# Latent attention: who scales the keys of a step, and who applies the queries' norm weights

## The chip, the cores and the metric

The kernel runs on one core of one Trainium2 chip. The metric is the device time of one execution in microseconds (us). TensorE does matrix products and transposes into PSUM, VectorE and ScalarE do elementwise work and can read PSUM, GpSimd does elementwise work on SBUF only in this kernel, SyncE issues the DMAs. Each engine works through its own program in order, and engines wait for each other by semaphores.

## The reference, cut to what matters

The network has two layers over 1024 latent tokens and 256 context tokens. The change lies in the second layer's mixer, latent attention with 8 heads. Per head, queries and keys have 192 columns: 128 plain ones and 64 rotary ones. Each token's row is RMS-normalised over all 192 columns, weighted, and its last 64 columns are rotated by position:

```
q = to_heads(rms_norm(c_q, q_a_g) @ w_uq, MLA_HEADS)
kv = to_heads(rms_norm(c_kv, kv_a_g) @ w_ukv, MLA_HEADS)
k_nope, v = kv[..., :MLA_NOPE], kv[..., MLA_NOPE:]
k = jnp.concatenate([k_nope, k_pe], axis=-1)       # k_pe is the same for all heads
q = rms_norm(q, qk_g_q)
k = rms_norm(k, qk_g_k)
# then the last 64 columns of q and k are rotated, softmax(q k^T * scale) @ v
```

## The kernel before

Function `latent_attention` makes, for each head, 8 query tiles and 10 key tiles of 128 tokens. Each is a **step** (class `Heads`, list `steps`), 144 in all. Three buffers `taken` (640 columns) pass a step on:

- TensorE `place(s)` (L2557) first transposes step s-2 (L2565; two 128-column blocks of `taken`), then multiplies step s into a PSUM bank (L2574 for queries, L2580 for keys). The transposes wait for semaphore `chain`, the product for the copy of the step before out of the bank (`out_set`).
- VectorE `take(s)` (L2868) copies the product and the transposed blocks from PSUM to `taken[:, s % 3]`.
- ScalarE `place(s)` (L2721) casts the values of step s-2 (L2727, keys only) and its transposed blocks (L2729), and takes the sum of squares of step s (L2735).
- GpSimd `step(s)` (L3017) waits for that sum. For keys: mean (L3027), columns times the norm weights `gq` (L3029), power -1/2 (L3031), columns times that root (L3034), the shared rotary columns `kbase` times the root, written twice (L3035). For queries: mean (L3039), root (L3042), rotary columns times their weights (L3044), then the rotation (L2995, L2997 twice, L3003).
- VectorE `low(s)` (L2870) subtracts the casts from the values of step s-2 (L2878 and L2880 for keys, L2883 and L2885 for queries); it waits for ScalarE's cast.

The work around it is laid out by hand in **slots**. Head 0 is made while the latents are projected (loop over `hd.first`, then `hd.tail`). From head 1 on a slot holds at most one step of the next head (`hd.beside`) beside the attention of the present one: per head 6 query steps, 10 key steps, the first 2 query steps of the head after, then 2 slots without a step. In a slot TensorE does `turn` (L2603, transposes probabilities, one key tile of four query tiles), `place`, one or two `score` pieces (L2590), and `sums` of the tile before (L2614). `turn` waits until VectorE's `low_p` of the tile before has read the bank. VectorE does, in this order: `highest` (L2898, row maximum of 1280 scores, in 2 of 5 slots) with L2902, `inverse` (L2909, 2 of 5 slots), `low_p` (L2893), `take`, `low`. ScalarE does `high_p` (L2742), exponentials (L2751), normalisation (L2757), then `place`. Slots with step and attention together are those of heads 2 to 7 and the last part of head 1; the slots of head 1 before have steps and scores alone.

From head 1 on all steps use one PSUM bank, so `place(s+1)` waits for `take(s)`.

Of the kernel before, what the change touches and what calls it, by code (L numbers as in the profile page):

```python
# [25 lines left out]
ALU = mybir.AluOpType  # L26
# [3 lines left out]
P = 128  # L30
# [29 lines left out]
NOPE = 128  # L60
# [2224 lines left out]
class Heads:  # L2285
# [13 lines left out]
    def __init__(self):  # L2299
        self.steps = [(kind, 0, t) for t in self.ORDER for kind in "kq" if kind == "k" or t < XT]  # L2300
        for h in range(1, AH):
            self.steps += [("q", h, t) for t in range(XT)] + [("k", h, t) for t in range(NT)]
        self.chained, n = [], 0
        for kind, _, _ in self.steps:
            n += 5 if kind == "k" else 7
            self.chained.append(n)

        at = {step[:1] + step[2:]: s for s, step in enumerate(self.steps) if step[1] == 0}
        self.first = [(at.get(("q", self.ORDER[p - 2])) if p >= 2 else None,
                       at.get(("k", self.ORDER[p - 1])) if 1 <= p <= NT else None) for p in range(NT + 2)]  # L2310
        self.tail = [self.OF_HEAD + n for n in range(self.LAG)]
        self.beside, self.up, self.pieces, self.maxed, self.scaled = {}, {}, {}, {}, {}
        for h in range(1, AH):
            for i in range(self.OF_HEAD):
                self.beside[2 * KEYT * (h - 1) - self.AHEAD + i] = self.OF_HEAD * h + self.LAG + i
            if h + 1 < AH:
                self.up[2 * KEYT * h - self.AHEAD - 1] = h + 1
        for i in range(AH * XT // 2):
            a, at = 2 * i, 5 * i - self.AHEAD
            for n, pieces in enumerate(([(a, 0)], [(a, 1)], [(a, 2), (a + 1, 0)], [(a + 1, 1)], [(a + 1, 2)])):  # L2320
                self.pieces[at + n] = pieces
            for m, done in ((a, at + 2), (a + 1, at + 4)):
                self.maxed[done + 1], self.scaled[done + 2] = m, m
# [13 lines left out]

    def make(self, s):
        return s if s < len(self.steps) else None

    def last(self, kind, h):

# [3 lines left out]
def latent_attention(nc, io, g):  # L2346
# [4 lines left out]
    with ExitStack() as st:  # L2351
# [3 lines left out]
        def ringed(name, shape, first):  # L2355
# [43 lines left out]
        taken = tile("taken", [P, 3, 640])  # L2399
        gq, gk = tile("gq", [P, QKD]), tile("gk", [P, QKD])  # L2400
        pe_in = [tile(f"pe_in{b}", [P, ROPE]) for b in range(2)]
        kpg, qpg, ta, tb = (tile(n, [P, ROPE]) for n in ("kpg", "qpg", "ta", "tb"))
        ssq, ms, rstd = ([tile(f"{n}{b}", [P, 1]) for b in range(2)] for n in ("ssq", "ms", "rstd"))
        lss, lms, lrs = (tile(n, [P, 2]) for n in ("lss", "lms", "lrs"))
        pss, pse = tile("pss", [P, NT]), tile("pse", [P, NT])
# [13 lines left out]
        based = sem("based")  # L2419
        uq_in = sem.pair("uq_in")  # L2420
        ukv_in, kvh_set, kvl_set = sem("ukv_in"), sem("kvh_set"), sem("kvl_set")
        made, out_set, sq_set, chain, hi_set, lo_set = (sem(n) for n in (
            "made", "out_set", "sq_set", "chain", "hi_set", "lo_set"))
        scored, max_raw, max_set, exp_set, inv_set, normed = (sem(n) for n in (
            "scored", "max_raw", "max_set", "exp_set", "inv_set", "normed"))
        turned, ph_set, pl_set, summed, o_set = (sem(n) for n in ("turned", "ph_set", "pl_set", "summed", "o_set"))
# [38 lines left out]
        with nc.Block() as block:  # L2465
# [61 lines left out]
            def _(pe):  # L2527
# [29 lines left out]
                def place(s):  # L2557
                    before = s - 1 if bank(s) == bank(s - 1) else s - 2
                    if before >= 0:
                        pe.wait_ge(out_set, before + 1)  # L2560
                    turn, make = hd.turn(s), hd.make(s)
                    if turn is not None:
                        pe.wait_ge(chain, hd.chained[turn])
                        for m, c0 in enumerate((first_col(turn), 512)):
                            last = nc.tensor.transpose(g.psum[:, bank(s), 256 + m * P:256 + (m + 1) * P],  # L2565
                                                       taken[:, turn % 3, c0:c0 + P], g.ident[:, :])
                    if make is not None:
                        kind, h, t = hd.steps[make]
                        if h == 0:
                            pe.wait_ge(c_set, order.index(t) + 1)  # L2570
                        if kind == "q":
                            pe.wait_ge(uq_in[h % 2], 16 * (h // 2 + 1))
                            for k in range(4):
                                last = nc.tensor.matmul(g.psum[:, bank(s), 64:256], cq[:, t, cols(k)], uq[h % 2][:, k, :],  # L2574
                                                        start=(k == 0), stop=(k == 3))
                        else:
                            pe.wait_ge(kvl_set, h + 1)
                            for k in range(2):
                                for n, (a, w) in enumerate(((ckh, ukvh), (ckh, ukvl), (ckl, ukvh))):
                                    last = nc.tensor.matmul(g.psum[:, bank(s), 0:256], a[:, t, cols(k)], w[:, k, :],  # L2580
                                                            start=(k == 0 and n == 0), stop=(k == 1 and n == 2))
                    last.then_inc(made, 1)
# [234 lines left out]
            def _(dve):  # L2817
# [41 lines left out]
                def take(s):  # L2859

                    turn, make = hd.turn(s), hd.make(s)
                    dve.wait_ge(made, s + 1)
                    if s >= 3:
                        dve.wait_ge(hi_set, s - 2)
                        if hd.steps[s - 3][0] == "k":
                            dve.wait_ge(lo_set, s - 2)
                    c = slice(256 if make is None else first_col(make), 256 if turn is None else 512)
                    nc.vector.tensor_copy(taken[:, s % 3, c], g.psum[:, bank(s), c]).then_inc(out_set, 1)  # L2868

                def low(s):  # L2870
                    turn = hd.turn(s)
# [58 lines left out]
                for p in range(NT + 2):  # L2930
                    if 1 <= p <= NT:
                        latent_norm(p - 1)
                    if 1 <= p < NT - 1:
                        low_h(p + 1)
                    if 1 <= p < NT - 2:
                        scale(p + 2)
                    if 1 <= p <= NT:
                        low_c(p - 1)
                    if p == 0:
                        low_up(0)  # L2940
                    for s in hd.first[p]:
                        if s is not None:
                            take(s)
                            low(s)
                low_up(1)
                for s in hd.tail:
                    take(s)
                    low(s)

                for slot in hd.SLOTS:  # L2950
# [5 lines left out]
                    if tile is not None:  # L2956
                        low_p(tile)
                    if slot in hd.beside:
                        take(hd.beside[slot])
                        low(hd.beside[slot])  # L2960
                    if slot in hd.up:
# [3 lines left out]
            def _(pool):  # L2965
# [51 lines left out]
                def step(make):  # L3017
# [2 lines left out]
                    kind, h, t = hd.steps[make]  # L3020
                    b = make % 3
                    n = hd.chained[make - 1] if make else 0
                    keys, pe, twice = taken[:, b, 0:NOPE], taken[:, b, 192:256], taken[:, b, 512:640]
                    pool.wait_ge(sq_set, make + 1)
                    settle(pool, g)
                    if kind == "k":
                        nc.gpsimd.tensor_scalar(hm[:, b:b + 1], ss[:, b:b + 1], pse[:, t:t + 1], 1.0 / QKD,  # L3027
                                                ALU.add, ALU.mult).then_inc(chain, 1)
                        nc.gpsimd.tensor_tensor(keys, keys, gq[:, 0:NOPE], ALU.mult).then_inc(chain, 1)  # L3029
                        pool.wait_ge(chain, n + 1)  # L3030
                        nc.gpsimd.tensor_tensor(hr[:, b:b + 1], hm[:, b:b + 1], g.mhalf[:, 0:1], ALU.pow).then_inc(chain, 1)  # L3031
                        pool.wait_ge(chain, n + 3)
                        settle(pool, g)
                        nc.gpsimd.tensor_scalar(keys, keys, hr[:, b:b + 1], None, ALU.mult).then_inc(chain, 1)  # L3034
                        nc.gpsimd.tensor_scalar(twice.rearrange("p (c n) -> p c n", c=2),  # L3035
                                                kbase[:, t, :].unsqueeze(1).to_broadcast([P, 2, ROPE]), hr[:, b:b + 1], None,
                                                ALU.mult).then_inc(chain, 1)
                    else:
                        nc.gpsimd.tensor_scalar(hm[:, b:b + 1], ss[:, b:b + 1], 1.0 / QKD, EPS,  # L3039
                                                ALU.mult, ALU.add).then_inc(chain, 1)  # L3040
                        pool.wait_ge(chain, n + 1)
                        nc.gpsimd.tensor_tensor(hrq[h % 2][:, t:t + 1], hm[:, b:b + 1], g.mhalf[:, 0:1],  # L3042
                                                ALU.pow).then_inc(chain, 1)
                        nc.gpsimd.tensor_tensor(qpg[:, :], pe, gq[:, NOPE:], ALU.mult).then_inc(chain, 1)  # L3044
                        pool.wait_ge(chain, n + 3)
                        rope(chain, n + 3, twice, qpg[:, :], t)

                root(0)
                root(1)
# [182 lines left out]
```

## Time and profile before

| what | us |
|---|---|
| time, median of 3 runs (lowest, highest) | 3046.19 (3045.0, 3051.21) |
| the profiled execution, its own time | 3043.5 |
| its span, first to last instruction | 3041.7 |
| TensorE products busy | 2825.2 (93%) |
| VectorE busy | 2121.7 (70%) |
| ScalarE busy | 1590.6 (52%) |
| GpSimd busy | 718.8 (24%) |

All times in the trace count from the start of the span. Latent attention takes about 1580 to 2300: head 0 is made from 1630 to 1750, head 1 up to 1815, and the heads 2 to 7 follow every 70.4 us. TensorE's granted clock is given as a share of full speed.

### The profile page before, as it was taken

To read this page: it belongs to the slowest core of one execution; us is meant where nothing else is said; L and a number is where in the kernel's file an instruction comes from. 1 tells how busy PE (TensorE), PEld (TensorE's weight loads), DVE (VectorE), ACT (ScalarE), POOL (GpSimd) and SP (SyncE) were. 2 spreads that over 40 slices of the span, in tenths; PEclk is the share of its full clock that TensorE was granted. 3 is DMA by queue.
4 is the path that set the end of the run, shared out by engine and by line. 5 is a ranking of instruction groups with operands and counts; after the bars stand their busy time and mean duration, and the time that the engine had idled before them with its cause. 6 is when DMAs were issued, how large, how long until landed. Compare 5 with 4: busy or idle time off the path is not lost. (4 is left out here: it accounts for less than half of the span.)

```text
span 3041.7 us, 47827 instructions
## 1 busy us (share of the span) xinstructions
PE 2825.2 (93%) x16934; PEld 2260.7 (74%) x16934; DVE 2121.7 (70%) x2557; ACT 1590.6 (52%) x2304; POOL 718.8 (24%) x1238
## 2 busy tenths in 40 slices
PE   7999997689699999999988889999998949999998
PEld 4767886668377777777767878888886738888887
DVE  4577944745777777677755467777765589999997
ACT  3212215633255555555544456766674237777775
POOL 1000002600112122121116766556520001111111
PEclk9999998989799999999998999999999979999999
DMA  6366315445888788787861000000012489999995
GB/s 244 132 208 215 124 55 207 152 163 201 312 338 295 291 295 302 301 297 289 291 225 57 12 17 17 17 20 17 8 68 105 151 330 387 397 388 394 398 398 185
DMA packets 129984, 631.45 MB, mean 208 GB/s; under 512 B 15057, under 2 KB 29521, under 8 KB 71090
## 3 DMA queue, kind: packets, MB, share of 16 engines
q1 hardware_dynamic: 117554, 591.87, 51.0%
q0 software_dynamic: 12288, 37.75, 5.0%
q8 instruction: 81, 1.33, 0.2%
q14 instruction: 61, 0.50, 0.1%
HBM read 563.41 MB, written 66.16 MB: 207 GB/s over the span
## 5 line engine op out<-in xcount | busy, mean ns | idle before, releaser
L2204 DVE TENSOR_TENSOR parts<-ring,parts 128x2048 fp32r<-128x2048 f32 x382 | 872.7, 2290 | 200.7 <-ACT parts L2134 196.1
L2134 ACT CAST parts<-ring 128x2048 fp32r<-128x2048 f32 x376 | 713.0, 1904 | 209.3 <-PE psum L2099 205.9
L2099 PE MATMUL psum<-parts,ex_xh 128*128 128x512 f32 x2048 | 636.5, 392 | 0.7 <-DVE ex_xl L2218 0.7
L2099 PEld LDWEIGHTS psum<-parts,ex_xh 128*128 128x128 f32 x2048 | 380.7, 188 | 84.6 <-issue 7.2
L2099 PE MATMUL psum<-parts,ex_xl 128*128 128x512 f32 x1024 | 399.5, 390 | 0.0
L2099 PE MATMUL psum<-parts,ex_hh 128*128 128x512 f32 x1024 | 326.5, 400 | 0.0
L481 PE MATMUL psum<-fr_whi,fr_hh 128*128 128x512 f32 x560 | 223.4, 401 | 5.3 <-DVE fr_hl L666 2.5
L2099 PEld LDWEIGHTS psum<-parts,ex_xl 128*128 128x128 f32 x1024 | 192.2, 188 | 41.0
L481 PE MATMUL psum<-fr_whi,fr_hl 128*128 128x512 f32 x560 | 218.8, 393 | 0.0
L481 PE MATMUL psum<-fr_wlo,fr_hh 128*128 128x512 f32 x560 | 217.8, 391 | 0.0
L2099 PEld LDWEIGHTS psum<-parts,ex_hh 128*128 128x128 f32 x1024 | 184.4, 188 | 43.0 <-issue 7.2
L2099 PE MATMUL psum<-parts,ex_hl 128*128 128x512 f32 x512 | 200.8, 392 | 0.0
L1336 PE MATMUL psum<-parts,mo_mix_high 128*128 128x512 f32 x576 | 187.5, 407 | 4.6 <-DVE mo_mix_low L1468 4.5
L727 DVE SCALAR_TENSOR_TENSOR conv_y<-conv_u,fr_taps,conv_y 128x1295 f32<-128x1295 f32 x120 | 179.9, 1560 | 0.0
L2002 POOL DMA_INDIRECT x_d<-ex_yc,idx_s x16 | 25.7, 1606 | 604.9 <-DVE ex_yc L2246 604.9
L2002 POOL DMA_INDIRECT out_x<-ring,idx_x x16 | 52.3, 3272 | 477.8 <-DVE ring L2239 477.8
L2590 PE MATMUL psum<-la_kh,la_qh 128*128 128x512 f32 (+1 forms) x384 | 146.3, 385 | 0.2
L2893 DVE TENSOR_TENSOR la_pTl<-psum,la_pTh 128x512 fp32r<-128x512 f32 x160 | 110.1, 688 | 48.2 <-ACT la_pTh L2742 43.9
L2590 PE MATMUL psum<-la_kl,la_qh 128*128 128x512 f32 (+1 forms) x384 | 136.6, 356 | 0.0
L1336 PEld LDWEIGHTS psum<-parts,mo_mix_high 128*128 128x128 f32 x576 | 105.7, 192 | 29.0 <-DVE mo_mix_low L1468 5.0
L2868 DVE COPY la_taken<-psum 128x448 f32<-128x448 f32 (+2 forms) x146 | 94.5, 647 | 45.8 <-PE psum L2580 27.8
L481 PEld LDWEIGHTS psum<-fr_whi,fr_hh 128*128 128x128 f32 x560 | 105.8, 189 | 26.3 <-DVE fr_hl L666 2.7
(325 smaller groups left out, 5511.3 us busy)
## 6 DMA issues: line engine op xcount, KB each, us to landing
ring<-in_moe_w SPq DMA_DIRECT2D x384, 1024.0 KB, 8.6
fr_raw<-in_mod_w SPq DMA_DIRECT2D x24, 1024.0 KB, 5.2
rec_d<-fr_work SPq DMA_DIRECT2D x72, 256.0 KB, 2.6
fr_raw<-in_ev_w_in SPq DMA_DIRECT2D x14, 1024.0 KB, 6.1
rest_w<-in_mod_w SPq DMA_DIRECT2D x12, 1024.0 KB, 17.7
ring<-rec_d SPq DMA_DIRECT2D x10, 1024.0 KB, 15.3
h_d<-ring SPq DMA_DIRECT2D x18, 512.0 KB, 3.0
fr_arena<-in_mod_w SPq DMA_DIRECT2D x8, 1024.0 KB, 12.2
```

The source lines that it names most:

```text
L481: last = nc.tensor.matmul(g.psum[:, bank(s), :], pairs[n][0][t][:, 4 * b + k, :], pairs[n][1][m % 3][:, k, :], start=(b == 0 and i == 0), ...
L727: nc.vector.scalar_tensor_tensor(conv.y[:, j, :], us, w, conv.y[:, j, :], ALU.mult, ALU.add).then_inc(conv_set[j], 1)
L1336: last = nc.tensor.matmul(g.psum[:, 1 + 2 * a.b + c, :], x_part[a.b][:, k * P:(k + 1) * P], w_part[:, k, c * BANK:(c + 1) * BANK], start=( ...
L2002: pool.indirect_dma_start(dst, bass.IndirectOffsetOnAxis(ap=idx[:, e:e + 1], axis=0), src[:, :], None, compute_op=ALU.add).then_inc(done, 16)
L2099: last = nc.tensor.matmul(g.psum[:, 2 + i % 2, :], x[:, 4 * b + k, :], w[n][:, k, :], start=(b == 0 and k == 0 and first == 0), stop=(b == ...
L2134: nc.scalar.copy(whi[m % RING][:, :, :], slot(i)[:, 4 * b:4 * b + 4, :]).then_inc(hi_set, 1)
L2204: nc.vector.tensor_tensor(wlo[n][:, :, :], slot(i)[:, 4 * b:4 * b + 4, :], whi[n][:, :, :].bitcast(F32), ALU.subtract).then_inc(lo_set, 1)
L2590: last = nc.tensor.matmul(score_bank(n, c), q, k[s][:, m, k0:k1], start=(i == 0), stop=(i == len(products) - 1))
L2868: nc.vector.tensor_copy(taken[:, s % 3, c], g.psum[:, bank(s), c]).then_inc(out_set, 1)
L2893: nc.vector.tensor_tensor(pTl[tile % 2][:, :], g.psum[:, turn_bank(tile), :], pTh[tile % 2][:, :].bitcast(F32), ALU.subtract).then_inc(pl_ ...
```

## The change

For keys, GpSimd keeps the mean and the root only. The other three multiplications become two on VectorE: a new function `scale_keys(s)` multiplies the 128 columns by the root and by the weights in one instruction, and the rotary columns by the root in another. It waits for the root, and it is called in each slot just ahead of `take(s+1)`. TensorE's transposes of a key step wait for a new semaphore `k_scaled`. For queries, VectorE multiplies the 64 rotary columns by their weights in an instruction of its own ahead of the copy in `take`; GpSimd rotates first and takes mean and root afterwards, and from head 1 on TensorE waits for the rotation alone.

```diff
-            n += 5 if kind == "k" else 7
+            n += 2 if kind == "k" else 6
...
-                        pe.wait_ge(chain, hd.chained[turn])
+                        kind, h, t = hd.steps[turn]
+                        if kind == "k":
+                            pe.wait_ge(k_scaled, hd.keys(turn))
+                        else:
+                            pe.wait_ge(chain, hd.chained[turn] - (2 if h else 0))
...
+                    if make is not None and hd.steps[make][0] == "q":
+                        nc.vector.tensor_tensor(taken[:, s % 3, 512:512 + ROPE], g.psum[:, bank(s), 192:256],
+                                                gq[:, NOPE:], ALU.mult)
                     nc.vector.tensor_copy(taken[:, s % 3, c], g.psum[:, bank(s), c]).then_inc(out_set, 1)
+
+                def scale_keys(s):
+                    if s < 0 or s >= len(hd.steps) or hd.steps[s][0] != "k":
+                        return
+                    t, b = hd.steps[s][2], s % 3
+                    keys, twice = taken[:, b, 0:NOPE], taken[:, b, 512:640]
+                    dve.wait_ge(chain, hd.chained[s])
+                    nc.vector.scalar_tensor_tensor(keys, keys, hr[:, b:b + 1], gq[:, 0:NOPE], ALU.mult, ALU.mult)
+                    nc.vector.tensor_scalar(twice.rearrange("p (c n) -> p c n", c=2),
+                                            kbase[:, t, :].unsqueeze(1).to_broadcast([P, 2, ROPE]), hr[:, b:b + 1], None,
+                                            ALU.mult).then_inc(k_scaled, 1)
...
                     if slot in hd.beside:
+                        scale_keys(hd.beside[slot] - 1)
                         take(hd.beside[slot])
                         low(hd.beside[slot])
...
-                        nc.gpsimd.tensor_tensor(keys, keys, gq[:, 0:NOPE], ALU.mult).then_inc(chain, 1)
                         pool.wait_ge(chain, n + 1)
                         nc.gpsimd.tensor_tensor(hr[:, b:b + 1], hm[:, b:b + 1], g.mhalf[:, 0:1], ALU.pow).then_inc(chain, 1)
-                        pool.wait_ge(chain, n + 3)
-                        settle(pool, g)
-                        nc.gpsimd.tensor_scalar(keys, keys, hr[:, b:b + 1], None, ALU.mult).then_inc(chain, 1)
-                        nc.gpsimd.tensor_scalar(twice.rearrange("p (c n) -> p c n", c=2),
-                                                kbase[:, t, :].unsqueeze(1).to_broadcast([P, 2, ROPE]), hr[:, b:b + 1], None,
-                                                ALU.mult).then_inc(chain, 1)
                     else:
+                        rope(chain, n, twice, twice[:, 0:ROPE], t)
                         nc.gpsimd.tensor_scalar(hm[:, b:b + 1], ss[:, b:b + 1], 1.0 / QKD, EPS,
                                                 ALU.mult, ALU.add).then_inc(chain, 1)
-                        pool.wait_ge(chain, n + 1)
+                        pool.wait_ge(chain, n + 5)
                         nc.gpsimd.tensor_tensor(hrq[h % 2][:, t:t + 1], hm[:, b:b + 1], g.mhalf[:, 0:1],
                                                 ALU.pow).then_inc(chain, 1)
-                        nc.gpsimd.tensor_tensor(qpg[:, :], pe, gq[:, NOPE:], ALU.mult).then_inc(chain, 1)
-                        pool.wait_ge(chain, n + 3)
-                        rope(chain, n + 3, twice, qpg[:, :], t)
```

The calls of `scale_keys(s - 1)` ahead of `take(s)` stand in the loops over `hd.first` and `hd.tail` too.

## Rows read from the trace of the kernel before

**Rows 1.** Windows of the attention: stretch, its length, busy us (instructions), granted clock, DMA.
```profile
1600.00:1800.00 200.00, 168.17 (x955) 149.48 (x954) 105.09 (x176) 86.81 (x262) 133.05 (x306) 0.92 0.08 24
1800.00:2200.00 400.00, 392.74 (x2379) 340.56 (x2378) 283.82 (x563) 278.14 (x627) 238.93 (x606) 1.00 0.05 17
```
**Rows 2.** Waits of TensorE, 1580 to 1800: waiter, released by, us total, times, longest.
```profile
PE psum L2565 <- POOL la_taken L3003: 10.2, 5, 3.4
PE psum L2565 <- POOL la_taken L3035: 8.9, 4, 4.4
```
**Rows 3.** Waits of TensorE, 1800 to 2240.
```profile
PE psum L2565 <- POOL la_taken L3035: 9.2, 20, 1.1
```
**Rows 4.** GpSimd's groups by form, 1640 to 2240: count, busy us, mean ns, idle before.
```profile
L3034 POOL TENSOR_SCALAR la_taken<-la_taken,ring 128x128 f32<-128x128 f32 x80 | 49.1, 613 | 16.9 <-POOL ring L3031 16.9
L3035 POOL TENSOR_SCALAR la_taken<-la_kbase,ring 128x128 f32<-128x128 f32 x80 | 48.9, 611 | 0.0
L3031 POOL TENSOR_TENSOR ring<-ring,mhalf 128x1 f32<-128x1 f32 x79 | 44.4, 562 | 0.0
L3029 POOL TENSOR_TENSOR la_taken<-la_taken,la_gq 128x128 f32<-128x128 f32 x79 | 36.1, 457 | 0.0
L3042 POOL TENSOR_TENSOR ring<-ring,mhalf 128x1 f32<-128x1 f32 x64 | 35.4, 552 | 5.3
L3044 POOL TENSOR_TENSOR la_qpg<-la_taken,la_gq 128x64 f32<-128x64 f32 x64 | 20.6, 322 | 0.0
```
**Rows 5.** VectorE's timeline in key steps of head 2: start us, us, instruction [idle before].
```profile
1845.83 0.69 DVE L2893 TENSOR_TENSOR la_pTl<-psum,la_pTh 128x512 fp32r<-128x512 f32 x1 [0.59 <-ACT la_pTh L2742]
...
1860.56 0.68 DVE L2868 COPY la_taken<-psum 128x512 f32<-128x512 f32 x1
1861.91 0.29 DVE L2878 TENSOR_TENSOR la_vl<-la_taken,la_vh 128x128 fp32r<-128x128 f32 x1 [0.67 <-ACT la_kh L2729]
1862.12 0.42 DVE L2880 TENSOR_TENSOR la_kl<-la_taken,la_kh 128x256 fp32r<-128x256 f32 x1
1862.68 0.69 DVE L2893 TENSOR_TENSOR la_pTl<-psum,la_pTh 128x512 fp32r<-128x512 f32 x1
1863.59 0.69 DVE L2868 COPY la_taken<-psum 128x512 f32<-128x512 f32 x1 [0.21 <-PE psum L2580]
...
1865.50 1.48 DVE L2898 TENSOR_REDUCE ring<-psum 128x1 f32<-128x1280 f32 x1
...
1867.74 0.68 DVE L2868 COPY la_taken<-psum 128x512 f32<-128x512 f32 x1
```
**Rows 6.** Groups of one run of key steps (head 2), 1844 to 1878.9, VectorE and TensorE.
```profile
L2893 DVE TENSOR_TENSOR la_pTl<-psum,la_pTh 128x512 fp32r<-128x512 f32 x10 | 6.9, 687 | 1.6 <-ACT la_pTh L2742 1.3
...
L2565 PE MATMUL psum<-ident,la_taken 128*128 128x128 f32 x20 | 4.0, 280 | 1.2 <-POOL la_taken L3035 1.2
```
**Rows 7.** The end of that run: the copy of its last key step, and the transposes behind it.
```profile
1875.31 0.68 DVE L2868 COPY la_taken<-psum 128x512 f32<-128x512 f32 x1
1876.05 0.44 PE L2565 MATMUL psum<-ident,la_taken 128*128 128x128 f32 x2
```
**Rows 8.** The plain key step above (rows 5) on ScalarE and GpSimd, and TensorE's transposes.
```profile
1862.00 0.19 ACT L2735 ACTIVATION_READ_ACCUMULATOR ring<-la_taken 128x1 f32 x1
1862.38 0.29 POOL L3027 TENSOR_SCALAR ring<-ring,la_pse 128x1 f32<-128x1 f32 x1
1862.43 0.41 PE L2565 MATMUL psum<-ident,la_taken 128*128 128x128 f32 x2 [0.52 <-POOL la_taken L3035]
```
**Rows 9.** VectorE's groups by form, whole span: prices of the added operations.
```profile
L967 DVE SCALAR_TENSOR_TENSOR re_state<-re_state,re_decay,psum 128x128 f32<-128x128 f32 x72 | 20.1, 339 | 0.2 <-PE psum L893 0.2
L2902 DVE TENSOR_SCALAR ring<-ring 128x1 f32<-128x1 f32 x64 | 13.7, 214 | 2.3
```
**Rows 10.** TensorE's longest waits for GpSimd in head 0 and in head 1.
```profile
1641.44 0.48 PE L2565 MATMUL psum<-ident,la_taken 128*128 128x128 f32 x2 [4.41 <-POOL la_taken L3035]
1785.46 0.66 PE L2565 MATMUL psum<-ident,la_taken 128*128 128x128 f32 x2 [2.73 <-POOL la_taken L3035]
```

More of the change, by code:

```diff
@@ L2339, in make, with keys @@
         return s if s < len(self.steps) else None
+    def keys(self, s):
+        return sum(1 for kind, _, _ in self.steps[:s + 1] if kind == "k")
     def last(self, kind, h):
@@ L2401, in latent_attention @@
         pe_in = [tile(f"pe_in{b}", [P, ROPE]) for b in range(2)]
-        kpg, qpg, ta, tb = (tile(n, [P, ROPE]) for n in ("kpg", "qpg", "ta", "tb"))
+        kpg, ta, tb = (tile(n, [P, ROPE]) for n in ("kpg", "ta", "tb"))
         ssq, ms, rstd = ([tile(f"{n}{b}", [P, 1]) for b in range(2)] for n in ("ssq", "ms", "rstd"))
@@ L2421, in latent_attention @@
         ukv_in, kvh_set, kvl_set = sem("ukv_in"), sem("kvh_set"), sem("kvl_set")
-        made, out_set, sq_set, chain, hi_set, lo_set = (sem(n) for n in (
-            "made", "out_set", "sq_set", "chain", "hi_set", "lo_set"))
+        made, out_set, sq_set, chain, k_scaled, hi_set, lo_set = (sem(n) for n in (
+            "made", "out_set", "sq_set", "chain", "k_scaled", "hi_set", "lo_set"))
         scored, max_raw, max_set, exp_set, inv_set, normed = (sem(n) for n in (
@@ L2942, in _ @@
                         if s is not None:
+                            scale_keys(s - 1)
                             take(s)
@@ L2946, in _ @@
                 for s in hd.tail:
+                    scale_keys(s - 1)
                     take(s)
@@ L3022, in step @@
                     n = hd.chained[make - 1] if make else 0
-                    keys, pe, twice = taken[:, b, 0:NOPE], taken[:, b, 192:256], taken[:, b, 512:640]
+                    twice = taken[:, b, 512:640]
                     pool.wait_ge(sq_set, make + 1)
```

## The prediction

> **What bounds the kernel now.** I read the windows first. In the attention's steady part, heads 2 to 7, TensorE is busy 392.7 of 400 us at a granted clock of 1.00; in the 200 us ahead of it, where heads 0 and 1 are made, it is busy 168.2 of 200 at 0.92 [rows 1]. So at most 7 us can be won in those 400, and more only ahead of them. The view of waits names what the change aims at: TensorE's transposes of a finished step wait for GpSimd, 10.2 us behind query steps and 8.9 us behind key steps before 1800 [rows 2], 9.2 us in 20 short waits after it [rows 3]. The groups by form say why: the key chain on GpSimd is 457 + 562 + 613 + 611 ns long, with a mean ahead of it [rows 4].
>
> Then I read VectorE in time order, as the change gives it work, and there the picture turns. The shares of the page (VectorE 70%) hide that in a run of key steps VectorE works as a closed ring. A plain slot goes: copy of the step, then 0.67 us without work until ScalarE has cast the values just copied, two subtractions, the subtraction of the probabilities, and the next copy; in two of five slots a row maximum of 1.48 us stands in it too [rows 5]. From copy to copy that is 3.03 us in the plain slot shown and 4.15 in the one with a maximum. The 0.67 us is a wait for its own result, so it is no room for other work. The run's only spare time on VectorE is the idle ahead of the probabilities and of the copy: 1.6 us ahead of the probabilities [rows 6] and one gap of 0.21 ahead of a copy [rows 5], in ten slots; 0.59 of it, at 1845.83 [rows 5], lies in the run's first slot, ahead of any scaling, so 1.2 us are usable. And at the run's end TensorE has no slack to VectorE: the copy of the last key step starts at 1875.31 and lasts 0.68, and the transposes that need its bank start at 1876.05, 0.06 us behind [rows 7]. So at the end of each run VectorE sets the pace, not GpSimd. The six heads repeat this run every 70.4 us.
>
> **The change part by part.** *Keys off GpSimd.* The chain loses 457 + 613 + 611 ns on GpSimd [rows 4]. In steady heads TensorE waited for it 1.2 us in a run [rows 6]; what is late next there is the copy, since the next product waits for it through the one bank. Mean and root remain: the square's sum is read at 1862.00 + 0.19, GpSimd starts 0.19 later [rows 8], and with 0.29 + 0.08 between + 0.56 the root is there at about 1863.3, just as VectorE has issued the subtraction at 1862.68 (+0.61). So the new wait adds next to nothing in a plain slot, and nothing in one with a maximum.
>
> *Two multiplications on VectorE, ahead of the next copy.* The trace has no such pair. The nearest row to the first is a scalar-tensor-tensor of 128x128 at 339 ns [rows 9]; neighbours overlap by 0.08 us (1861.91 + 0.29 against 1862.12 in [rows 5]), so it holds the engine 0.26. The second lies between a one-column multiplication by a pointer at 214 ns [rows 9] and a two-input one of 128 columns at 0.29 [rows 5]; I take 0.30, less 0.08, 0.22. The pair is 0.48 us. Bounds: 0.26, two one-column operations that overlap (2 x 0.13), and 0.66, both end to end with a little wait (0.34 + 0.32). I take 0.48, as its first term has a row of its own shape. Behind the pair are queued the copy, ScalarE's casts (which start on it), VectorE's subtractions, the next maximum and the next probabilities; TensorE waits for the copy and for the probabilities.
>
> *Sum for a steady head.* Ten key steps are scaled: 10 x 0.48 = 4.8 us, less the 1.2 that VectorE had idle: its ring ends 3.6 us later. The copy at 1875.31 has nine scalings ahead of it: 4.3 less 1.1, so 3.2 later, and with only 0.06 us of slack the transposes go with it. TensorE had two pauses under 0.2 us right behind, which go; 3.0 us stay. It can't win them back, as the next slots hold 98% work. The 1.2 us of waits for GpSimd are inside this figure: TensorE now stands there for the copy instead. Six heads: +18.0 us. At the bounds: 9 x 0.26 - 1.1 = 1.2, so +1.0 a head and +6; 9 x 0.66 - 1.1 = 4.8, so +4.6 a head and +28.
>
> *Queries.* VectorE gets a product of 64 columns from PSUM. The copy of 448 columns takes 0.61 in the same timeline and that of 512 0.68, so a column is 1.1 ns and the new operation about 0.2, of which 0.13 holds the engine; at least 0, at most 0.3. In steady heads the query slots have VectorE idle for more than that and TensorE is the bound: 0, and 0.1 a head if the cover is gone. The chain ahead of the transposes loses mean, root and weights (552 + 322 ns for the last two, 1.2 us with the mean and the gaps) from head 1 on, and 0.4 us in head 0, where TensorE still waits for all of it [rows 4].
>
> *Head 0.* The longest wait is at 1641.44, 4.41 us [rows 10]. The root is there 1.7 us earlier than the scaled keys were, VectorE then takes 0.48: 1.3 us won. The stretch behind it is TensorE's own work or chains that move along with it.
>
> *Head 1.* Its query steps have no attention beside them. Of the five waits for the rotation that make the 10.2 us [rows 2], two are for head 0's last query steps, where 0.4 us goes off each, and three for head 1's, where 1.2 goes off; with steps that came 3.0 apart, about 3.5 us are won by the first key step. Then the run of key steps loses again: per step 0.48, less idle, so by the end of the run about 0.3 us are lost in all, where the 8.9 us of waits for keys are replaced by waits for the copy. I count +0.3, between -3 (nothing given back) and +2 (at 0.66 a step).
>
> Sum: +18.0 - 1.3 + 0.3 = +17 us on the profiled execution's 3043.5, that is 3060.5. The median of the runs lies 2.7 above that execution, so 3063. What follows the attention (last projection, experts) waits for its end and moves as a whole.
>
> **The rivals.** *Faster.* VectorE has room, and the waits for GpSimd were the bound: 10.2 + 8.9 + 9.2 = 28.3 us go [rows 2, 3], less some 6 that stay in head 0 behind mean and root: -22 us, 3024. It decides at the point where the ring absorbs the pair: 10 x c = 1.2, c = 0.12 us. One one-column multiplication alone holds VectorE 0.13 [rows 9]; so this speaks against it, and for it only the size of the waits. Chance 0.07.
> The Trainium skill, page GPSIMD Engine Reference, section 4.1 Engine selection, sends elementwise multiplication on a tile to VectorE, GpSimd being about twice slower with two inputs. By that rule the change gains, as this rival says. The trace agrees on the price of one operation (457 ns on GpSimd [rows 4], 0.29 us on VectorE for the same 128 columns [rows 5]) and not on the place: the cheaper engine is the one that ends last in the run.
>
> *No change.* The pair costs near its lower bound (0.26) and head 1 keeps 3 us: +6 - 1.3 - 3, about +2, 3048 on the median. For it: the second multiplication has one tensor input and may be quicker than I take it. Against it: the first has a row at 339 ns. Chance 0.14.
>
> *TensorE's clock falls as well.* The new stands are of about 1 us, several in a run. Before, the transposes behind a wait of 2.73 us took 0.66 [rows 10] against 0.44 at the full level [rows 7], which is half as long again: the granted level had dropped. If the mean granted clock of the steady part fell to 0.97, its 393 us of work would last 12 us longer: 3075. Against it: 20 waits of up to 1.1 us left it at 1.00 [rows 1, 3]. Chance 0.12.
>
> **How the numbers follow.** Forecast 3063, chance 0.67; its own range by the bounds of the pair is 3051 to 3075 (+6 to +28 for the heads, -1.3 for head 0, head 1 with them). The clock adds the upper end, 3077, no change the lower: 3048 takes in half of it. Outside are faster and half of no change. About 0.2%, 6 us, is what a measurement of this kernel can tell from no change: faster 0.07, within 0.14, slower 0.79.
>
> **What the profile would show.** Right: in heads 2 to 7 the copies of a key run lie some 0.45 us further apart, a head lasts 73.4 us instead of 70.4, TensorE's busy share there falls from 98% to some 94%, and its waits name VectorE's copy (L2868) or the subtraction of the probabilities (L2893) where they named GpSimd. GpSimd's busy time falls by some 1.7 us a key step. The query steps of head 1 come about 2.6 us apart instead of 3.0, and its key steps with waits for the copy. Wrong: heads of 70.4 us or less, key copies at the old distance, or a pair well below 0.4 us. If a head is longer but the granted clock is below 1.00, the third rival holds. If TensorE waits on for the keys' chain in every slot, then the root comes later than I worked out, and the price is the wait and not the pair.

## The result, and the profile after

| what | before | after |
|---|---|---|
| time, median (lowest to highest, runs), us | 3047.89 (3045.0 to 3051.21, 5) | 3063.02 (3061.22 to 3068.56, 5) |
| ratio, 95% interval | | 1.0055 (1.0044 to 1.0066) |
| the profiled execution: own time, span, us | 3043.5, 3041.7 | 3068.56, 3066.8 |
| GpSimd busy, us | 718.8 | 571.5 |
| VectorE busy, us | 2121.7 | 2164.3 |

The change is slower, by 15.1 us in the medians. Of the 25.1 us between the two spans, 7.2 arise ahead of all that the change touches: the first step's copy starts at 1637.94, where it started at 1630.71. From there to the last copy of the attention the trace loses 17.8 us. Below, "early" and "late" are counted from that first copy, in starts of VectorE's copies.

Windows of the kernel after, in the columns of [rows 1]:

```profile
1600.00:1800.00 200.00, 168.10 (x965) 149.25 (x964) 116.43 (x219) 88.92 (x261) 104.45 (x239) 0.93 0.11 36
1800.00:2200.00 400.00, 379.85 (x2272) 323.32 (x2271) 301.10 (x692) 270.21 (x606) 128.40 (x366) 1.00 0.05 16
```

In the steady part TensorE is busy 95% where it was 98%, at the same clock of 1.00, and GpSimd has half the work. TensorE's waits there, 1800 to 2260 (for before: [rows 3]):

```profile
PE psum L2573 <- DVE la_taken L2879: 13.1, 34, 0.4
PE psum L2611 <- DVE la_pTl L2915: 9.5, 20, 1.2
PE psum L2598 <- ACT ring L2759: 0.9, 6, 0.2
```

GpSimd is gone from the list. In its place stand VectorE's copy (L2879, before L2868) and its subtraction of the probabilities (L2915, before L2893): 22.6 us in place of 9.2. VectorE's timeline, in the slots of [rows 5] and at the end of the run and of the next one:

```profile
1867.65 0.69 DVE L2915 TENSOR_TENSOR la_pTl<-psum,la_pTh 128x512 fp32r<-128x512 f32 x1
1868.30 0.35 DVE L2887 SCALAR_TENSOR_TENSOR la_taken<-la_taken,ring,la_gq 128x128 f32<-128x128 f32 x1
1868.57 0.28 DVE L2888 TENSOR_SCALAR la_taken<-la_kbase,ring 128x128 f32<-128x128 f32 x1
1868.77 0.68 DVE L2879 COPY la_taken<-psum 128x512 f32<-128x512 f32 x1
1870.12 0.29 DVE L2900 TENSOR_TENSOR la_vl<-la_taken,la_vh 128x128 fp32r<-128x128 f32 x1 [0.67 <-ACT la_kh L2737]
...
1871.55 0.35 DVE L2887 SCALAR_TENSOR_TENSOR la_taken<-la_taken,ring,la_gq 128x128 f32<-128x128 f32 x1
1871.82 0.28 DVE L2888 TENSOR_SCALAR la_taken<-la_kbase,ring 128x128 f32<-128x128 f32 x1
1872.01 0.68 DVE L2879 COPY la_taken<-psum 128x512 f32<-128x512 f32 x1
1873.91 1.48 DVE L2920 TENSOR_REDUCE ring<-psum 128x1 f32<-128x1280 f32 x1
...
1876.62 0.68 DVE L2879 COPY la_taken<-psum 128x512 f32<-128x512 f32 x1
...
1884.90 0.68 DVE L2879 COPY la_taken<-psum 128x512 f32<-128x512 f32 x1
...
1958.41 0.68 DVE L2879 COPY la_taken<-psum 128x512 f32<-128x512 f32 x1
```

The pair holds VectorE from 1871.55 to 1872.01, 0.46 us, and nothing is idle around it; the 0.67 us ahead of L2900 stand as before. The copies lie 3.24 and 4.61 us apart, where they lay 3.03 and 4.15 apart [rows 5]: the slot with a maximum takes the whole pair, the plain one swallows its idle time of 0.21 us ahead of the copy first. The last key copies of two heads (1884.90, 1958.41) are 73.5 us apart instead of 70.4.

The waits of its transposes of steps from 1580 to 1800 are these (for before: [rows 2]):

```profile
PE psum L2573 <- POOL ring L3061: 6.2, 2, 3.2
PE psum L2573 <- DVE la_taken L2879: 5.6, 5, 1.9
PE psum L2573 <- DVE la_taken L2888: 3.2, 1, 3.2
PE psum L2573 <- POOL la_taken L3028: 1.5, 2, 0.8
```

L3061 is the queries' root, which the change puts last in the chain; in head 0 TensorE still waits for it. The timeline of all engines at the end of head 0 (two copies, the transposes that wait for their steps, and the products behind):

```profile
1742.88 0.61 DVE L2879 COPY la_taken<-psum 128x448 f32<-128x448 f32 x1
...
1746.81 0.41 PE L2573 MATMUL psum<-ident,la_taken 128*128 128x128 f32 x2 [3.17 <-POOL ring L3061]
1747.05 1.47 PE L2582 MATMUL psum<-ring,la_cq 128*128 128x192 f32 x8
...
1748.70 0.61 DVE L2879 COPY la_taken<-psum 128x448 f32<-128x448 f32 x1
...
1750.56 0.91 POOL L3022 TENSOR_TENSOR la_tb<-la_taken,la_cs 128x32 f32<-128x32 f32 x2
...
1753.06 0.66 PE L2573 MATMUL psum<-ident,la_taken 128*128 128x128 f32 x2 [3.02 <-POOL ring L3061]
1753.52 2.59 PE L2582 MATMUL psum<-ring,la_cq 128*128 128x192 f32 x8
```

### The profile page after: what moved, and what is told of

The parts are those of the page before. It is cut to its first block and busy times, and to the rows that moved or that the text cites. A ratio compares the mean times of both kernels' runs of the same rounds, so it can differ in the third digit from the quotient of the medians.

```text
span 3066.8 us, 47661 instructions
## 1 busy us (share of the span) xinstructions
PE 2836.3 (92%) x16934; PEld 2260.9 (74%) x16934; DVE 2164.3 (71%) x2781; ACT 1593.9 (52%) x2304; POOL 571.5 (19%) x934
## 5 line engine op out<-in xcount | busy, mean ns | idle before, releaser
L2915 DVE TENSOR_TENSOR la_pTl<-psum,la_pTh 128x512 fp32r<-128x512 f32 x160 | 110.1, 688 | 45.4 <-ACT la_pTh L2750 41.6
L481 PEld LDWEIGHTS psum<-fr_whi,fr_hl 128*128 128x128 f32 x560 | 105.7, 189 | 22.9
```

The source lines that it names most:

```text
L481: last = nc.tensor.matmul(g.psum[:, bank(s), :], pairs[n][0][t][:, 4 * b + k, :], pairs[n][1][m % 3][:, k, :], start=(b == 0 and i == 0), ...
L2915: nc.vector.tensor_tensor(pTl[tile % 2][:, :], g.psum[:, turn_bank(tile), :], pTh[tile % 2][:, :].bitcast(F32), ALU.subtract).then_inc(pl_ ...
```

## The experiments

The theory: in a run of key steps VectorE is a closed ring (copy, wait for ScalarE's cast, subtractions, probabilities, next copy), and what stands ahead of the copy lengthens it by its own engine time. The rivals: the new wait for GpSimd's root sets the price; or the queries' half does; or any work of that size on VectorE costs as much, wherever it stands. Ratios are against runs of the kernel before on the same chip.

**Each half alone.** The queries' half on the kernel before, and the keys' half alone:

```diff
+                    if make is not None and hd.steps[make][0] == "q":
+                        nc.vector.tensor_tensor(taken[:, s % 3, 512:512 + ROPE], g.psum[:, bank(s), 192:256],
+                                                gq[:, NOPE:], ALU.mult)
...
```

> The queries' half of the change alone; the keys stay on GpSimd as before. My theory (the pair of key multiplications ahead of the copy lengthens VectorE's ring) says that nothing slows the steady heads here: 70.4 us a head, as before, and some 2 to 3.5 us won at the end of head 0 and in head 1, where the transposes waited 10.2 us for the rotation; so 3044 to 3046 us beside 3047.9. The rival that VectorE's extra product per query step is what slows the heads says 71 us or more a head and 3050 or more.

Measured: 3044.75, ratio 0.9992 (0.9983 to 1.0001); heads of 70.4 us. In the trace head 2 starts 2.7 us early, as expected; the medians show 0.9. TensorE still waits for GpSimd's keys (1800 to 2240):

```profile
PE psum L2566 <- POOL la_taken L3039: 9.1, 20, 1.1
```

> The keys' half alone: the pair on VectorE ahead of the next copy, the queries as before. My theory puts the whole loss here: 73.4 to 73.5 us a head as with the whole change, six heads +18.5 us, 1.3 us won at head 0's longest wait, none of the queries' gain, and head 1 loses about 2: 3064 to 3068 us. If the loss came from the queries' product on VectorE, heads would last 70.4 us and the time would be below 3050.

Measured: 3064.46, ratio 1.0055 (1.0041 to 1.0068), heads of 73.5 us. The loss is the keys' half. The queries' half is worth 2.8 us in its own trace, all ahead of head 2, and 4.0 beside the keys' half: at the last copy the trace of the keys' half is 21.8 us late, that of the whole change 17.8.

**The pair's work without its meaning.** The kernel before, with two spare instructions of the same shapes, ahead of the copy or behind it:

```diff
+                        dead_pair(hd.beside[slot] - 1)
                         take(hd.beside[slot])
```

> The kernel before, GpSimd's chains untouched, with a pair of the same two shapes added on VectorE ahead of the copy in the slots of heads 1 to 7; it writes a spare tile that nobody reads, and waits for nothing. My theory says that the place on VectorE alone is the cause: 73.0 to 73.6 us a head, +16 to +20 for six heads and 1 to 4 more in head 1: 3064 to 3071 us. The rival that VectorE's wait for GpSimd's root ahead of the copy is the cause says that a pair without a wait costs little: below 71 us a head, 3047 to 3052.

Measured: 3064.93, ratio 1.0065 (1.0049 to 1.0080), heads of 73.5 to 73.9 us.

> The kernel before with the same spare pair on VectorE (it writes a tile that nobody reads), now behind the copy instead of ahead of it. My theory: the pair stands in VectorE's wait for ScalarE's cast and costs nothing, 70.4 to 70.6 us a head, 3045 to 3048 us. The rival that the amount of VectorE's work counts says 73.5 us a head and 3065, as with the spare pair ahead of the copy.

Measured: 3046.91, ratio 1.0007 (0.9998 to 1.0016), heads of 70.6 to 70.7 us. GpSimd kept its whole chain in both. So the same two instructions cost 3.1 us a head or more on one side of the copy and 0.25 on the other, and neither the root nor GpSimd's relief has a part in that. The 0.25 us do not arise in the ring: from the first to the last key copy of head 2 it is 32.05 us before, 32.07 with the pair behind the copy and 35.38 with the pair ahead of it.

**The whole change with the pair behind the copy.**

```diff
-                        scale_keys(hd.beside[slot] - 1)
                         take(hd.beside[slot])
+                        scale_keys(hd.beside[slot] - 1)
```

> The whole change with one thing moved: the pair comes right behind the copy of the next step instead of ahead of it, in the 0.67 us that VectorE waits there for ScalarE's cast. My theory: the pair (0.48 us) is covered, the ring is as long as before, 70.2 to 70.9 us a head (the transposes may wait up to 0.5 us for the pair at a run's end), and the gain of heads 0 and 1 stays: 3042 to 3048 us. The rival that the mere amount of work on VectorE is what costs (0.48 us a step, wherever it stands) says 73 us a head and 3063, as with the whole change. The rival of the granted clock says the same, as TensorE's stands would not go.

Measured: 3039.41, ratio 0.9981 (0.9972 to 0.9990), below what was expected. VectorE's timeline and TensorE's waits from 1800 to 2240:

```profile
1858.33 0.68 DVE L2879 COPY la_taken<-psum 128x512 f32<-128x512 f32 x1
1858.93 0.34 DVE L2887 SCALAR_TENSOR_TENSOR la_taken<-la_taken,ring,la_gq 128x128 f32<-128x128 f32 x1
1859.19 0.28 DVE L2888 TENSOR_SCALAR la_taken<-la_kbase,ring 128x128 f32<-128x128 f32 x1
1859.68 0.29 DVE L2900 TENSOR_TENSOR la_vl<-la_taken,la_vh 128x128 fp32r<-128x128 f32 x1 [0.21 <-ACT la_kh L2737]
```

```profile
PE psum L2573 <- DVE la_taken L2888: 9.0, 19, 0.5
PE psum L2598 <- ACT ring L2759: 1.2, 7, 0.3
PE psum L2611 <- DVE la_pTl L2915: 0.2, 1, 0.2
```

The pair now lies in the gap for the cast: of 0.67 us idle 0.21 remain, and the run of key steps does not get longer (31.91 us from the first to the last key copy of head 2, 32.05 before). The probabilities keep TensorE waiting only once, for 0.2 us; it waits for the pair itself instead, half a microsecond at most. Heads take 70.7 us, and what heads 0 and 1 win stays won: head 2 starts 7.8 us early, against 0.8 with the change as it is.

**Without the wait for the root.** VectorE's pair waits for ScalarE's square only, and takes a constant in place of the root.

```diff
-                    dve.wait_ge(chain, hd.chained[s])
+                    dve.wait_ge(*((sq_set, s + 1) if hd.steps[s][1] else (chain, hd.chained[s])))
+                    root = g.mhalf[:, 0:1] if hd.steps[s][1] else hr[:, b:b + 1]
...
```

Not shown: both instructions of the pair take `root`, and ScalarE's square of a step now waits for GpSimd's root of three steps before, so that the sum is not overwritten while GpSimd still reads it.

> The whole change, but from head 1 on the pair multiplies by a constant column in place of the root, so it waits for the sum of squares alone and no longer for GpSimd's root (the keys' normalisation is left out there). The root came about as VectorE was done with the probabilities, so my theory says that its wait is worth next to nothing: 73.3 to 73.5 us a head, 3060 to 3064 us. The rival that VectorE's wait for GpSimd ahead of the copy is what costs says 70.5 us a head and 3042 to 3046.

Measured: 3059.32, ratio 1.0046 (1.0030 to 1.0061), 0.7 us below the range expected. Heads of 73.3 us: in a steady head the new wait is worth 0.2 of the 3.1 us. Head 2 starts 3.9 us early against 0.8: in head 1, whose key slots have steps and scores alone for the most part, it costs 3 us once (the run of head 1 takes 48.63 us, 51.64 with the change, 48.98 before).

**Other sizes ahead of the copy.** The 128 columns alone (GpSimd keeps the rotary ones), and the pair twice:

```diff
+                        nc.gpsimd.tensor_scalar(twice.rearrange("p (c n) -> p c n", c=2),
+                                                kbase[:, t, :].unsqueeze(1).to_broadcast([P, 2, ROPE]), hr[:, b:b + 1], None,
+                                                ALU.mult).then_inc(chain, 1)
...
```

> Half the pair at the place where the change puts it: VectorE scales the 128 columns ahead of the copy (0.26 us a step), GpSimd the rotary columns. By the sum of the prediction, nine scalings less VectorE's idle of 1.1 us and less 0.2 for TensorE's pauses: 9 x 0.26 - 1.3 = 1.0, so 71.4 us a head, six heads +6, and heads 0 and 1 win 2 to 5: 3046 to 3050 us. If a step's delay did not go with the engine time of the pair but with the fact that VectorE takes part in the keys' chain at all (a wait, a semaphore), heads would stay at 73 us or more and 3060.

Measured: 3048.5, ratio 1.0011 (1.0001 to 1.0020), heads of 71.8 us.

```diff
                         scale_keys(hd.beside[slot] - 1)
+                        dead_pair(hd.beside[slot] - 1)
                         take(hd.beside[slot])
```

> The whole change, and in the slots of heads 1 to 7 a second, spare pair of the same two instructions ahead of each copy (it writes a tile that nobody reads). If what a key run loses goes with the time that VectorE takes between two wide products, nine slots of a head take another 0.46 us each, so that nothing is left over to hide it: the heads were 70.4 us before, 71.8 with the 128 columns alone ahead of the copy (0.26 us a slot), 73.5 with the pair (0.46), that is some 8.6 us per us; another 0.46 gives 73.5 + 4.0 = 77.5 us a head and 3063 + 6 x 4.0 = 3087 (range 3084 to 3091). The rival, that the pair costs by its place in the queue (once by the wait for GpSimd's root, whatever VectorE does beside it), gives 73.5 us a head and about 3063.

Measured: 3093.97 in one execution, heads of 77.8 us; TensorE's waits, 1800 to 2270, and VectorE with both pairs:

```profile
PE psum L2573 <- DVE la_taken L2879: 32.9, 43, 0.9
PE psum L2611 <- DVE la_pTl L2923: 11.2, 24, 1.2
```

```profile
1882.39 0.34 DVE L2887 SCALAR_TENSOR_TENSOR la_taken<-la_taken,ring,la_gq 128x128 f32<-128x128 f32 x1
...
1883.31 0.68 DVE L2879 COPY la_taken<-psum 128x512 f32<-128x512 f32 x1
```

The two pairs hold VectorE 0.92 us. With c the time ahead of the copy, 70.4 + 9c - 1.1 gives 71.6, 73.4 and 77.6 us a head for 0.26, 0.46 and 0.92; measured were 71.8, 73.5 and 77.8. The sum holds within 0.2 us at all three sizes, so the price is engine time in the ring. The total was expected 7 us too low. Of these, 3.6 are head 1's own key run: it has a spare pair too, and the sum left it out. Another 2.0 are the heads, 26.0 us over all six in place of 24.

**The 128 columns behind the copy.** The work is split as in the version with the 128 columns alone (VectorE scales these, GpSimd the rotary ones), but VectorE's part stands behind the copy:

> The pair taken apart: VectorE scales the 128 columns behind the copy of the next step (0.26 us in place of 0.46), GpSimd scales the rotary columns as before the change, right behind the root. The transposes then wait 0.2 us less for VectorE, and GpSimd is done earlier than that. My theory: 70.3 to 70.6 us a head and the gain of heads 0 and 1, 3037 to 3040 us, level with the whole change with the pair behind the copy or 1 to 2 us faster. If GpSimd's chain is late for the transposes again, some 1 us a head is lost: 3043.

Measured: 3037.96, ratio 0.9970 (0.9959 to 0.9981), heads of 70.2 us. TensorE's waits, 1800 to 2240:

```profile
PE psum L2574 <- issue: 4.3, 19, 0.2
PE psum L2612 <- DVE la_pTl L2913: 2.2, 8, 0.3
...
PE psum L2574 <- POOL la_taken L3056: 0.2, 1, 0.2
```

With GpSimd's half as short as this, and VectorE's in the gap, no wait above 0.3 us is left there.

**The root at the end of head 0.** In head 0 too TensorE waits for the rotation only: first with the change as it is, then with the version just shown.

```diff
-                            pe.wait_ge(chain, hd.chained[turn] - (2 if h else 0))
+                            pe.wait_ge(chain, hd.chained[turn] - 2)
```

> The whole change, and in head 0 too TensorE's transposes of a query step wait for the rotation alone, no longer for mean and root, which the changed order puts last. What is to be told apart: where head 0 and head 1 lose what the prediction counted on. Theory: after the change two waits of 3.17 and 3.02 us for the root stand at the end of head 0, and the second is followed by work at the lower clock (the next product takes 2.59 us instead of 1.47). Mean and root take 0.19 + 0.55 us and a gap of 0.1, so each wait becomes 0.8 shorter: 1.7 us, and up to 1.1 more if the clock then stays up; the first key copy of head 1 comes 1.7 to 2.8 us earlier than with the change, and the time is about 3061 (3060 to 3062). The rival: the waits end at the rotation or at VectorE's copy no earlier than before, or the key run of head 1 is set by its own ring and gives it back; 3063 within 1 us.

Measured: 3060.48, ratio 1.0047 (1.0030 to 1.0065). TensorE at the steps shown above for the kernel after:

```profile
1739.65 0.41 PE L2573 MATMUL psum<-ident,la_taken 128*128 128x128 f32 x2 [2.25 <-POOL la_taken L3028]
1739.89 1.47 PE L2582 MATMUL psum<-ring,la_cq 128*128 128x192 f32 x8
...
1745.39 0.41 PE L2573 MATMUL psum<-ident,la_taken 128*128 128x128 f32 x2 [1.64 <-DVE la_taken L2879]
1745.64 1.47 PE L2582 MATMUL psum<-ring,la_cq 128*128 128x192 f32 x8
```

The waits are 0.9 and 1.4 us shorter, no product behind them runs at the lower clock, and the first key step of head 1 comes 7.4 us early, against 3.5. That is 3.9 us, more than the 1.7 to 2.8 expected; 4.1 are left at the attention's end. But 1.35 of it are there at head 0's 17th copy, ahead of both waits, where two versions with the same head 0 (the whole change, and the one with the pair twice) differ by 0.9; what comes behind is 2.5, within the range.

> The version with the 128 columns on VectorE behind the copy and the rotary columns on GpSimd, and in head 0 too TensorE waits for the rotation alone. If what head 0 wins moves the whole of the rest, as the steady heads of that version are TensorE's own work (70.2 us each), 1.7 to 2.8 us of its 3038 go: 3035.2 to 3036.3, ratio about 0.9963. If it is given back in head 1: 3038, ratio 0.997.

Measured: 3034.8, ratio 0.9958 (0.9946 to 0.9970): the fastest here, faster than both kernels. The trace has only 0.7 us of it from this edit (the last copy 8.9 us early instead of 8.2), less than the 1.7 expected: the version without it had lost less there (its first four query steps of head 1 took 11.0 us; see below). The rest of the 3 us between the two medians lies ahead of the attention or in the spread of the runs; the intervals overlap.

## Why the prediction was right, and where it was not

**Bound and price: right.** VectorE's ring set the key runs. The pair held 0.46 us (0.48 taken), a head grew by 3.1 (3.0), six heads from head 2's start to the end by 18.7 (18.0). From the first to the last key copy of head 2 it is 35.24 us, 32.05 before: 3.2 more, as summed, or 0.35 a copy on average, where the forecast's list of signs said 0.45. Of these 3.2 us, 0.1 came back behind the run and not 0.2. GpSimd lost 147.3 us; less the queries' 64 x 0.322, that is 1.6 us a key step (1.7). The new wait for the root adds 0.2 us to a steady head, next to nothing, as said.

**Queries in steady heads: right.** The product of 64 columns took 219 ns and the heads of the queries' half alone are 70.4 us.

**Head 0: the wait right.** The longest wait was 3.17 us in place of 4.41, so 1.2 were won there (1.3). From the eighth to the 17th copy the steps are 0.7 to 1.7 us early, 1.3 at the last of them. That this meets the forecast so closely is chance: in the version with the pair twice, whose head 0 is the same, it is 2.2 us.

**Head 1: the sum right, the step wrong.** Forecast was that 0.4 us go off each of head 0's last two waits and 1.2 off each of three in head 1, so that the query steps come 2.6 us apart; 3.5 won by that (its parts add up to 4.4), 4.8 in all by the first key step. Measured were 3.5 in all, and none of it between the copies of head 1's query steps: 25.22 us before, 25.24 after. The 3.5 us were there at head 1's first copy: 1.3 by the 17th copy of head 0 and 2.0 at its last, behind the first of the two waits. Of these 2.0, 0.6 are the chain, and most of the rest is the clock, as the product behind the wait took 1.47 us in place of 2.76. The two waits before the change:

```profile
1741.51 0.66 PE L2565 MATMUL psum<-ident,la_taken 128*128 128x128 f32 x2 [3.43 <-POOL la_taken L3003]
1741.97 2.76 PE L2574 MATMUL psum<-ring,la_cq 128*128 128x192 f32 x8
...
1749.09 0.41 PE L2565 MATMUL psum<-ident,la_taken 128*128 128x128 f32 x2 [1.44 <-POOL la_taken L3003]
```

Two things failed.

- The first four steps took 12.46 us instead of 12.13. The step that failed is "two are for head 0's last query steps, where 0.4 us goes off each". From copy to transposes the first chain took 3.93 us (1742.88 to 1746.81; 4.55 before), the second 4.36 (1748.70 to 1753.06; 4.32 before). The weights' 0.4 us are gone from both, but the rotation's two products of 32 columns on GpSimd took 0.46 us in the first (0.77 before) and 0.91 in the second (0.46 before); why is not shown. So the second chain gave nothing, TensorE stood 3.02 us where it had stood 1.44, and the lower clock, which before had slowed two products inside head 0 (2.76 and 2.70 us), now fell on the product of head 1's second step. The forecast had no clock in it there. With the root out of that wait (the last but one run) these four steps take 10.45 us, 2.6 each, as forecast. Most of the difference is the clock: three versions that keep the root there, but in which no product of these steps ran at the lower clock, take 10.7 to 11.0 us (the queries' half alone, the whole pair behind the copy, the 128 columns behind the copy). Three others, in which two products did, take 13.4 (without the wait for the root, the 128 columns ahead, the pair twice).
- The other four take 12.77 or 12.78 us in every version with the queries' half, 13.09 before. The 1.2 us did go off the wait for GpSimd, but two row maxima stand in these steps, and VectorE's copy comes right behind each. At the next step TensorE stood for that copy. GpSimd's wait was replaced, not removed. The wait before the change, then the two after it:

```profile
1768.26 0.41 PE L2565 MATMUL psum<-ident,la_taken 128*128 128x128 f32 x2 [1.91 <-POOL la_taken L3003]
```

```profile
1771.13 0.41 PE L2573 MATMUL psum<-ident,la_taken 128*128 128x128 f32 x2 [0.75 <-POOL la_taken L3028]
...
1774.80 0.44 PE L2573 MATMUL psum<-ident,la_taken 128*128 128x128 f32 x2 [0.80 <-DVE la_taken L2879]
```

Then the key run of head 1, from its first key copy to the first copy that belongs to head 2's slots, gave back 2.7 us (3.8 forecast): 51.64 us, before 48.98. The step "per step 0.48, less idle" failed here, though its size came near: without the wait for the root the run takes 48.63 us, pair and all. Most of its slots have no probabilities to pass the time until the root is there: four of its ten pairs wait for it, 0.7 to 1.0 us each and 3.4 in all. So the price is the wait, which the forecast had put at nothing from a slot that has them. The longest of the four, in the kernel after:

```profile
1795.24 0.35 DVE L2887 SCALAR_TENSOR_TENSOR la_taken<-la_taken,ring,la_gq 128x128 f32<-128x128 f32 x1 [1.00 <-POOL ring L3055]
```

Head 2 starts 0.8 us early, where 1.0 followed from the forecast's parts: a sum of two misses that cancel. That the predicted median is met so closely is luck beyond this: the sum said +17 us on one execution, the trace has +17.8 and the medians +15.1, as the runs of before came out 1.7 us higher this time.

**The rivals.** *Faster* fell with its own point: it needed 0.12 us ahead of the copy, and even the one instruction of 0.26 costs 1.4 us a head. It did point at something real: the waits for GpSimd are worth removing, but only from the other side of the copy. The Trainium skill, page GPSIMD Engine Reference, section 4.1 Engine selection, sends elementwise multiplications to VectorE, where those with two inputs are about twice as fast. The runs agree that VectorE is the faster (345 ns for both multiplications of the 128 columns in one instruction, 457 + 613 on GpSimd; 281 ns for the rotary columns, 611 on GpSimd [rows 4]). They also show that the same move is a loss of 0.55% ahead of the copy and a gain of 0.19% behind it. *TensorE's clock* stayed at 1.00 in the steady part; at the end of head 0 two products no longer ran at the lower clock, and one of head 1's took 1.1 us more. *No change* needed a pair near 0.26 us; with 0.26 us ahead of the copy the kernel measured 1.0011.

## What to carry to other kernels

An engine that is 70% busy can still be the bound of a stretch: follow it once around, from a result that it hands out to the point where it waits for the answer, and add new work inside that wait, never between the last input and the hand-over. A wait for an engine is worth its length only if the next-latest input is earlier; look for that input before pricing the gain, slot by slot where slots differ. Where the order of a chain is changed, look for the places that still wait for its end.

## What was not expected of the hardware

Groups and durations of the new operations in the kernel after, on VectorE (count, shortest/median/longest in ns, first and last start):

```profile
L2887 DVE SCALAR_TENSOR_TENSOR la_taken<-la_taken,ring,la_gq x80: 340/345/354, 1646.7 to 2255.2; 128x128 f32<-128x128 f32 x80
L2888 DVE TENSOR_SCALAR la_taken<-la_kbase,ring x80: 277/281/284, 1647.0 to 2255.4; 128x128 f32<-128x128 f32 x80
L2877 DVE TENSOR_TENSOR la_taken<-psum,la_gq x64: 206/219/226, 1647.2 to 2214.4; 128x64 f32<-128x64 f32 x64
```

The pair's durations add up to 0.63 us, and it holds VectorE 0.46: each neighbour starts 0.08 us or so before the one ahead has ended. The Trainium skill, page VectorE: DVE Perf Modes, section The DRAIN you can't avoid, says of the drain behind an operation that a next one which is not held starts earlier than its end; the trace agrees. Summing durations would have put a steady head at 75 us.

Ten more operation pairs a head, 4.6 us of VectorE's time, cost 0.25 us a head when each lies in a wait of 0.67 us for ScalarE.

In the kernel after, two waits of almost the same length were followed by different clocks: behind the one of 3.17 us eight products took 1.47 us, behind the one of 3.02 they took 2.59 and the transposes 0.66 instead of 0.41, so TensorE ran at the lower of the two levels. The granted clock was 1.00 from 1746.7 to 1748.6 and 0.53 from 1753.0 to 1756.0. The same pair of waits (3.2 us, then 2.8 to 3.0) stands in three later versions (without the wait for the root, the 128 columns ahead, the pair twice), and there too the full level followed the first and the lower one the second. What tells the two apart was not tried.
